# Two hybrid layers on one core: how the merges get their operands, and how the first units of a layer are ordered

### What is the reference?

```python
h = rmsnorm(x, norm_g); proj = h @ w_in            # all columns of all mixers, z and gates
y_i = mixer_i(...) * silu(z_i)                     # i = 0, 1, 2 (SSD of layer 2: gate and norm of its own)
branch_i = y_i @ w_branch_i                        # 512 (SSD: 1024) -> 1024 channels
merged = sum_i sigmoid(gate_pre_i) * branch_i
x = x + merged @ w_out
```

### Which lines change?

- Plan: the branch-0 units of all g come first, then branches 1 and 2 by g. In layer 2 those of g 0 to 2 use the two narrow weight slots.
- Layer 2, branch 0: its product with silu(z) is made in 512-token pieces in blocks 4 to 6 of RWKV (`EARLY`), the sigmoid by exp, log, exp on ScalarE, two products on GpSimd.
- The other operands are made one by one, one for each unit step. Branch 2 is read where the mixer left it; its store and reload are dropped. The last group norm of RWKV is done in the merge steps.
- Gates: sigmoid(x) is written as (1 + tanh(x/2))/2, the factor 1/2 goes into the operands, and the product with the PSUM bank becomes (gate + 1) * bank.
- The first four units after norm1 and norm2 run together, k-tile by k-tile, in four banks. The weights of the first units are split in norm1 beside the sums, ahead of the scaled tiles. The squares of norm1 are summed by TensorE alone; the sums of norm2 and final2 are taken beside the last out unit, the last square in two halves.

```diff
         for g in range(4):
-            for i in range(3):
+            self.branch_tiles(1, g, 0, "w_branch0", 4)
+        for g in range(4):
+            for i in (1, 2):
                 self.branch_tiles(1, g, i, f"w_branch{i}", 4)
...
+def pe_group(k, e, units):
...
+    for kk in range(KD):
+        for u, view in zip(units, views):
...
+            for n, (a, b) in enumerate(PRODUCTS):
+                op = e.matmul(view, w[:, a, kk, :], k.src[u.src][:, b, kk, half_cols(u.n)], start=kk + n == 0,
+                              stop=kk == KD - 1 and n == 2)
...
+GROUPED = [(kind, (i, n)) for kind in ("u", "sk") for i in range(2) for n in range(HALVES)]
...
-            e.activation(gate, gate, ACT.Sigmoid).then_inc(*k.up("gate_sigmoid", layer, n))
+            e.activation(gate, gate, ACT.Tanh, scale=0.5).then_inc(*k.up("gate_tanh", layer, n))
...
-            e.tensor_tensor(to, ps, room.gate[:, n % 3, half_cols(half)], ALU.mult).then_inc(*k.up("dense_vector", u.n_unit))
+                op = e.scalar_tensor_tensor(out=to, in0=gate, scalar=1.0, in1=ps, op0=ALU.add, op1=ALU.mult)
...
+    opening = k.plan.splits[0] if name == "norm1" else ()
+    for i in opening[:2]:
+        act_weights(k, e, i)
...
+EARLY = {4: (0, 1, 2), 5: (3, 4, 5), 6: (6, 7)}
...
+def act_early_gate(k, e, pieces):
+
+    s = k.merge[2]
+    steps = (("exp", ACT.Exp, -1.0, 0.0), ("log", ACT.Ln, 1.0, 1.0), ("sigmoid", ACT.Exp, -1.0, k.log_half))
+    for n, (name, function, scale, bias) in enumerate(steps):
+        for p in pieces:
...
+            e.activation(s.early_z[p], s.early_z[p], function, scale=scale, bias=bias).then_inc(*k.up("rw_scalar", "early_" + name, p))
...
+def merge_steps(layer):
...
+    units = [("branch", (layer, g, 0, t, half)) for g in range(4) for t in range(2) for half in range(HALVES)]
+    last = [([], [], ("out", (layer, KD - 1, 0, 1)))]
+    if layer == 1:
+        units = [("gate", (1, P * n, 0, half)) for n in (22, 23) for half in range(HALVES)] + units
+        loads = [[(0, 0), (0, 1)], [(0, 2)], [(0, 3)], [(2, 0), (2, 1)], [(2, 2), (2, 3), (1, 0), (1, 1)], [(1, 2), (1, 3)]]
+        made = [[x] for x in [(0, kk) for kk in range(4)] + [(2, kk) for kk in range(4)] + [(1, kk) for kk in range(4)]]
+    else:
+        loads = [[(1, 0), (1, 1), (2, 0), (2, 1), (2, 2), (2, 3), (1, 2), (1, 3)], [], [], [], [(1, 4)], [(1, 5)], [(1, 6)], [],
+                 [(1, 7)]]
+        made = [["norm"], [(1, 0), "mean"], [(1, 1), "square"], ["affine", (1, 2)], [(1, 3)], [(2, 0)], [(2, 1)], [(2, 2)],
+                [(2, 3)], [(1, 4)], [(1, 5)], [(1, 6)], [(1, 7)]]
```

More of the change, by code:

```diff
@@ L295, in __init__ @@
         self.gate_turn = {u: n for n, u in enumerate(gates)}
+        self.last_gate = {layer: max(u.n_unit for u in self.units if u.kind == "gate" and u.key[0] == layer) for layer in (1, 2)}
         self.gate_before = {u: gates[n - 2] for n, u in enumerate(gates) if n >= 2}
@@ L487, in weights, with operand @@
         return self.slots[t.slot][:, :, 0:t.kt * t.ncol].rearrange("p s (k n) -> p s k n", k=t.kt)
+    def operand(self, src, s, kk, n):
+        if src == "branch20":
+            return self.merge[2].first[n][:, s, kk, :]
+        return self.src[src][:, s, kk, half_cols(n)]
     def staged(self, t, half):
@@ L553, in pe_units, with act_weights, pool_weights @@
         yield
+def act_weights(k, e, i):
+    t = k.plan.tiles[i]
+    if t.before is not None:
+        e.wait_ge(*k.at("dense", k.plan.tiles[t.before].last))
+    for half in range(2):
+        e.wait_ge(*k.at(f"weights_in{t.stages[half]}", i, half))
+        ks = slice(half * t.kt // 2, (half + 1) * t.kt // 2)
+        e.activation(k.weights(t)[:, 0, ks, :], k.staged(t, half), ACT.Copy).then_inc(*k.up("weight_high", i, half))
+def pool_weights(k, e, i):
+    t = k.plan.tiles[i]
+    for half in range(2):
+        ks = slice(half * t.kt // 2, (half + 1) * t.kt // 2)
+        w = k.weights(t)
+        e.wait_ge(*k.at("weight_high", i, half))
+        e.tensor_tensor(w[:, 1, ks, :], k.staged(t, half), w[:, 0, ks, :], ALU.subtract).then_inc(*k.up("weight_low", i, half))
 def act_units(k, e):
@@ L559, in act_units @@
     for u in k.plan.units:
[L560 to L567, removed]
+        for i in k.plan.splits.get(u.n_unit, ()) if u.n_unit else ():
+            act_weights(k, e, i)
         for s in range(u.steps - 1):
@@ L652, in act_units @@
             e.wait_ge(*k.at("dense_pool", "sum", layer, d, 2, half))
-            e.activation(k.h[:, 0, d, half_cols(half)], k.merge[layer].total[:, total_room(d, half), :], ACT.Copy).then_inc(
+            e.activation(k.h[:, 0, d, half_cols(half)], k.merge[layer].total[2 * d + half], ACT.Copy).then_inc(
                 *k.up("merged_high", layer, d, half))
@@ L754, in dve_units @@
             n, d = gate_tile(u), 2 * g + t
-            e.wait_ge(*k.at("gate_sigmoid", layer, n))
-            if layer == 2 and i == 1:
+            e.wait_ge(*k.at("gate_tanh", layer, n))
+            rooted = layer == 2 and i == 1
+            if rooted:
                 if half == 0:
@@ L788, in pool_units @@
     for u in k.plan.units:
[L789 to L796, removed]
+        for i in k.plan.splits.get(u.n_unit, ()) if u.n_unit else ():
+            pool_weights(k, e, i)
         for s in range(u.steps - 1):
@@ L813, in pool_units @@
             e.wait_ge(*k.at("merged_high", layer, d, half))
-            e.tensor_tensor(k.h[:, 1, d, half_cols(half)], k.merge[layer].total[:, total_room(d, half), :],
+            e.tensor_tensor(k.h[:, 1, d, half_cols(half)], k.merge[layer].total[2 * d + half],
                             k.h[:, 0, d, half_cols(half)], ALU.subtract).then_inc(*k.up("dense_pool", "merged", layer, d, half))
@@ L863, in sp_gate @@
     if n >= 3:
-        m = n - 3
-        e.wait_ge(*k.by_vector("branch", layer, m // 6, m // 2 % 3, m % 2, 1))
+        g, i, t = gate_place(n - 3)
+        e.wait_ge(*k.by_vector("branch", layer, g, i, t, 1))
     e.dma_start(k.merge[layer].gate[:, n % 3, :], gates[row:row + P, :]).then_inc(*k.landing(f"gate_in{n % 3}", layer, n))
@@ L958, in plan_rooms @@
     s.sq, s.mean = s.scaled[:, 0], s.scaled[:, 1]
[L960 to L971, removed]
+    plan_merge_rooms(k)
     k.norm = {}
@@ new lines, in pe_square_sum @@
+def pe_square_sum(k, e, name, kk, part=None):
+    s, first = k.norm[name], SUMMED[name] - 1
+    e.wait_ge(*(k.at("square_added", name, kk) if kk == first > 0 else k.at("square", name, kk, part)))
+    for n in range(HALVES) if part is None else (part,):
+        if kk == first:
+            view, before = k.ring.take(("norm", name, n), ("norm_scalar", name, "log", n))
+            if before is not None:
+                e.wait_ge(*k.at(*before))
+        op = e.matmul(k.bank("norm", name, n), k.ones, (s.sum if kk == first else summand(s, name, kk))[:, half_cols(n)],
+                      start=kk == first, stop=kk == KD - 1)
+    op.then_inc(*k.up("square_sum", name, kk, part) if part is not None else k.up("square_sum", name, kk))
@@ L1027, in pe_norm @@
 def pe_norm(k, e, name):
-    s = k.norm[name]
     for kk in range(KD):
         yield norm_steps(name)
[L1031 to L1038, removed]
-        op.then_inc(*k.up("square_sum", name, kk))
+    if name in AFTER_OUT.values():
+        pe_square_sum(k, e, name, KD - 1, 1)
+    else:
+        for kk in range(SUMMED[name] - 1, KD):
+            pe_square_sum(k, e, name, kk)
     yield 0
@@ L1092, in pool_norm @@
         yield norm_steps(name)
+    for i in k.plan.splits[0] if name == "norm1" else ():
+        pool_weights(k, e, i)
     yield 0
@@ L2886, in pe_rwkv @@
     yield 0
-    for part in range(3):
-        pe_group_norm(k, e, NB - 1, part)
 def pe_group_norm(k, e, blk, part):
@@ L2972, in act_rwkv @@
     yield 0
-    for part in range(3):
-        act_group_norm(k, e, NB - 1, part)
 def act_group_norm(k, e, blk, part):
@@ L3130, in dve_rwkv @@
     yield 0
-    for part in range(3):
-        dve_group_norm(k, e, NB - 1, part)
 def dve_group_norm(k, e, blk, part):
@@ new lines, in act_early_high, with pool_early_gate @@
+def act_early_high(k, e, pieces):
+    s = k.merge[2]
+    for p in pieces:
+        e.wait_ge(*k.at("rw_pool", "early_gated", p))
+        e.activation(s.first[p % 2][:, 0, p // 2, :], s.early_y[p], ACT.Copy).then_inc(*k.up("rw_scalar", "early_high", p))
+def pool_early_gate(k, e, pieces):
+    s = k.merge[2]
+    for p in pieces:
+        e.wait_ge(*k.at(f"early_y{p}"))
+        e.wait_ge(*k.at(f"early_z{p}"))
+        e.tensor_tensor(s.early_y[p], s.early_y[p], s.early_z[p], ALU.mult).then_inc(*k.up("rw_pool", "early_product", p))
+    for p in pieces:
+        e.wait_ge(*k.at("rw_pool", "early_product", p))
+        e.wait_ge(*k.at("rw_scalar", "early_sigmoid", p))
+        e.tensor_tensor(s.early_y[p], s.early_y[p], s.early_z[p], ALU.mult).then_inc(*k.up("rw_pool", "early_gated", p))
@@ new lines, in pool_early_low @@
+def pool_early_low(k, e, pieces):
+    s = k.merge[2]
```

(111 more changed lines are left out.)

297 lines of the change are left out of this document (192 added, 105 removed).

### What does the profiler show before the change?

The page is one execution under the profiler, slowest core; times in us unless marked ns, Lnnn a source line. Parts: engine busy times, 40 slices in busy tenths (PEclk is TensorE's granted clock), DMA queues, the critical chain, the costliest instruction groups (busy, mean ns, idle before and its releaser), DMA issues.

```text
span 3223.4 us, 48432 instructions
## 1 busy us (share of the span) xinstructions
PE 2839.9 (88%) x20418; PEld 1547.1 (48%) x20418; DVE 1482.3 (46%) x2425; ACT 1165.3 (36%) x2067; POOL 1046.8 (32%) x917
## 2 busy tenths in 40 slices
PE   3899997898988869989888999889999999975998
PEld 1563464474445624435544445444444666651443
DVE  8761513214984432121477554453366544433322
ACT  3213323335773344232577422122144212114321
POOL 3213311111110027432577335667222111102651
PEclk8899997898999979989999999799999999987999
DMA  3632210120121064312000211122022010016432
GB/s 119 106 87 97 73 43 22 38 79 14 59 92 40 31 231 160 122 46 98 18 24 26 74 43 53 62 76 85 33 79 82 29 38 32 29 66 220 152 105 83
DMA packets 123513, 238.94 MB, mean 74 GB/s; under 512 B 15968, under 2 KB 37088, under 8 KB 123296
## 3 DMA queue, kind: packets, MB, share of 16 engines
q1 hardware_dynamic: 102560, 198.09, 19.2%
q10 hardware_dynamic: 20736, 37.76, 3.2%
HBM read 166.99 MB, written 67.63 MB: 73 GB/s over the span
## 4 chain that ended last, share of the span: by engine, by line
PE 55%; DVE 8%; ACT 6%; POOL 3%; DMA 2%; issue 1%; SPq 0%; DVEq 0%; POOLq 0%; ACTq 0%
PE bank L542 39%; DVE arena L2202 1%; PE bank L545 1%; PE bank L2803 1%; DVE arena L2210 1%; PE bank L2796 1%; PE bank L1791 1%; ACT arena L2181 1%; PE bank L2355 1%; PE bank L1773 1%; DVE arena L3300 1%; PE bank L2365 1%; POOL arena L2610 1%; ACT arena L3286 1%; PE bank L2786 1%
## 5 line engine op out<-in xcount | busy, mean ns | idle before, releaser
L542 PE MATMUL bank<-arena 128*128 128x512 bf16 (+2 forms) x8208 | 1864.9, 386 | 151.9 <-POOL arena L3319 62.9
L542 PEld LDWEIGHTS bank<-arena 128*128 128x128 bf16 (+2 forms) x8208 | 794.1, 98 | 1177.4 <-issue 160.5
L795 POOL TENSOR_TENSOR arena<-arena 128x512 bf16<-128x512 f32 (+2 forms) x364 | 484.8, 1354 | 1281.2 <-ACT arena L567 1281.1
L585 ACT ACTIVATE arena<-bank 128x512 f32<-128x512 f32 x144 | 85.5, 593 | 548.1 <-PE bank L542 539.4
L567 ACT ACTIVATE arena<-arena 128x512 bf16<-128x512 f32 (+2 forms) x364 | 204.5, 613 | 15.5 <-DMA arena<-in_dense 15.3
L773 DVE TENSOR_TENSOR arena<-bank,arena 128x512 f32<-128x512 f32 x96 | 65.1, 690 | 148.6 <-PE bank L542 116.4
L545 PE MATMUL bank<-arena 128*128 128x256 bf16 (+1 forms) x1152 | 122.7, 268 | 0.0
L2202 DVE TENSOR_SCALAR arena<-arena 128x512 f32<-128x512 f32 x72 | 57.4, 825 | 140.3 <-ACT arena L2167 140.0
L545 PEld LDWEIGHTS bank<-arena 128*128 128x128 bf16 x1152 | 109.7, 97 | 13.0
L1324 DVE TENSOR_TENSOR arena<-arena 128x16 f32<-128x16 f32 (+9 forms) x182 | 104.7, 575 | 6.4
L808 POOL TENSOR_TENSOR arena<-arena 128x512 f32<-128x512 f32 x64 | 81.9, 1285 | 77.5 <-DVE arena L773 77.5
(11 more groups left out here) (392 smaller groups left out, 3782.3 us busy)
## 6 DMA issues: line engine op xcount, KB each, us to landing
arena<-in_dense SPq DMA_DIRECT2D x356, 256.0 KB, 2.9
arena<-gates_second SPq DMA_DIRECT2D x40, 512.0 KB, 4.6
gates_first<-arena ACTq DMA_DIRECT2D x72, 256.0 KB, 2.0
arena<-gates_first SPq DMA_DIRECT2D x36, 512.0 KB, 4.6
gates_second<-arena ACTq DMA_DIRECT2D x72, 256.0 KB, 2.1
arena<-in_xT SPq DMA_DIRECT2D x16, 512.0 KB, 4.8
arena<-y_second SPq DMA_DIRECT2D x16, 512.0 KB, 4.3
y_first<-arena SPq DMA_DIRECT2D x3, 2048.0 KB, 7.1
```

The lines of the kernel that those rows point to most:

```text
L542: op = e.matmul(out, w[:, a, own, u.m0:u.m0 + u.mw], src[:, b, kk, half_cols(u.n)], start=kk + n == 0, stop=kk == u.kt - 1 and n == 2)
L585: e.activation(k.gate_out[:, slot, :], ps, ACT.Copy).then_inc(*done)
L795: e.tensor_tensor(w[:, 1, ks, :], k.staged(t, half), w[:, 0, ks, :], ALU.subtract).then_inc(*k.up("weight_low", i, half))
```

### How long did it take before?

| | us |
|---|---|
| median of 3 runs | 3223.62 (3221.78 to 3226.75) |
| the profiled execution's own time | 3224.6 |
| its span in the profile | 3223.4 |
| TensorE matmul busy | 2839.9 (88%) |
| VectorE, ScalarE, GpSimd busy | 1482.3, 1165.3, 1046.8 |
| mean granted TensorE clock | 0.938 of full |

### What was predicted before the run?

Matmuls were taken to bound the kernel almost everywhere, with TensorE starving at four places. The terms 42 + 25 + 12 + 8 + 3 - 5 gave 85 us saved, so 3138 us, with 3095 to 3185 in 8 cases of 10.

### Did it help?

Faster: a run takes 3.2% less time than it did.

The change made the kernel faster: 3120.78 us (median of four runs, 3114.73 to 3122.08) against 3222.7 us for the kernel before beside it, a ratio of 0.9679 (95% interval 0.9662 to 0.9696), some 102 us less. The profiled execution has a span of 3120.8 us and a mean granted clock of 0.952 (0.938 before).

What follows compares the result with a forecast made beforehand.

Steps and rivals of the forecast that it cites:

- second merge: Layer 2's merge after RWKV: 59.95 us of TensorE idle time, blamed on serial operand rounds behind loads; about 42 us saved.
- first merge: Merge after sparse attention: 33.97 us of TensorE idle time, twelve operand rounds remain against sixteen branch-0 units; about 25 us saved.
- second norm: Around the second norm: grouped first units work while their operands arrive; about 12 us saved.
- opening: First 80 us of the kernel: grouped units help, but VectorE, busy 69.56 us, binds; only about 8 us saved.
- earlier square sums: Sums of squares taken earlier: some 3 us more saved.
- loss in RWKV: RWKV stage: early gating adds ScalarE and GpSimd work where TensorE is busy 372.42 of 400 us; about 5 us lost.
- the way that was named for a slower kernel: Early gating delays three RWKV blocks some 15 us each, ScalarE's rounds keep merge idle time: about 3235 us; slower, chance 0.05.

### Why was the prediction right, and where its terms were off?

The forecast was 3138 us (3095 to 3185), 85 us less than before; measured were 3120.8 us, 102 us less. Direction and range held. The forecast was a sum of six terms, second merge 42, first merge 25, second norm 12, opening 8, earlier square sums 3, loss in RWKV 5; the trace shows 51.0, 24.2, 7.8, 18.7, no gain and no loss in their place.

**Main cause.** TensorE no longer stands idle in the two merges. Its waits there fell from 32.8 to 12.5 us and from 58.6 to 14.0 us, the first merge became 24.2 us shorter and the second 51.0: three quarters of the gain. The operations that make an operand last as long as before (silu 1040 ns, product 1763, high half 1109). Work was moved, and loads began sooner; there is hardly less work. With the operands made in one batch, not one beside each unit, the kernel took 3139.1 us, and TensorE stood 24.3 us in one piece in the first merge.

**The first merge, forecast 25 us, was right in size and in mechanism.** The forecast spread the rounds of the operands (silu, product, halves) over units that can run already. 24.2 us came; the batch returned 16.3 of them. Sigmoid in place of tanh returned 9, because silu and sigmoid need a table load of 1283 ns at each change and nine more fell into this merge.

**The second merge, forecast 42 us, gave 51.0, and the reason given was half wrong.** The forecast named the serial rounds of silu, product and halves as the cause of the idle time, and the loads that these stand behind only in passing. With TensorE held until the last group norm and four operands were done, the kernel took 3125.1 us, some 5 us more than the changed kernel, which the noise hides. With the loads of the merge also put behind that group norm and a store of the mixer's output, as the kernel before had them, it took 3138.1 us, the wait for the first operands went from 13.8 to 28.8 us, and the stage from 303.9 to 322.6. The operands in one batch added 3.5 us to the stage on top of that, and 8.5 us by themselves. So the largest part that was found is the chain ahead of the first round: the loads behind the mixer's own round trip. These three together returned 28.5 of the 48.7 us by which this stage was longer before (346.3 us) than in four traces that leave it as the change made it (297.6 on average). Some 20 us were not returned by any combination that was run, and their cause is open. They are nearly all waits of TensorE (58.6 us before, 39.4 us with all three put back). The kernel before also loaded fourteen pieces of weights between the store and the first operand, which took 12.7 us; the table loads of the sigmoid cost 7 us by themselves in this merge; and the order of the branches and the three rooms that the kernel before loaded its operands into were changed too. None of these was run together with the three.

**The second norm, forecast 12 us, was right.** The forecast let the first four units work while the scaled tiles arrive. 7.8 us show in the profiled run, 6.7 to 13.3 against all traces that leave this stage alone; with the units one by one the stage was 9 to 16 us longer than in the runs that leave it alone.

**The earlier square sums, forecast 3 us, show no gain.** No run put them back. In the trace the pause from the last unit to the next layer's first unit went from 11.4 to 7.9 us and that from the last unit to the end of the kernel from 20.7 to 17.0, but 4.6 us of sums that had stood in each pause now stand between the matmuls of that unit, where TensorE has no gap to fill.

**The opening, forecast 8 us, was mis-sized: it gave 18.7.** The step was "VectorE is busy 69.56 of 80 us, so VectorE binds". VectorE's share did not fall (69.33 us), but the same 80 us then held other work: S5's preparation had moved into them (27.0 us of its largest group, not 21.5). Two things were missed. First, TensorE was what S5 waited for in the kernel before: its first unit began at 56.6 us, behind weights that were split last, and it had no gap from there to S5's transposes. With the weights split late S5 began at 113.7 us, with the units one by one at 111.2, against 102.3. Only in the changed kernel does VectorE set TensorE's start, which waits at 36.9 us for the first tile that VectorE made. Second, VectorE's busy time was not a fixed amount of work. Its operations on 128x16 elements take 0.17 us alone, but many of them 1 to 2 us beside wide GpSimd additions, and the change took those additions away from beside them: the first scaled tile came at 30.3 us, not 35.9. Five idle GpSimd additions put back moved it to 41.0 us and S5 to 110.4; the whole time of that kernel, 3129.0 us, can't be told from the changed kernel's. The three parts overlap: taken back one at a time they return 11.4, 8.9 and 8.1 us, together more than 18.7. A share of busy time that contains blocked time looks like work.

**The loss in RWKV, forecast 5 us, is not there.** The stage took 364.6 us in the profiled run against 360.2 before, but the same code took 358.6 to 364.6 in nine traces, 360.6 on average. GpSimd's busy time in that window rose from 48.41 to 75.59 us and ScalarE's from 79.80 to 94.86 without making the stage longer, so the way that was named for a slower kernel, early gating that holds up the RWKV chain, did not come about.

### What carries over to other kernels?

When an engine stands at a stage boundary, follow the chain to the very first load of the next stage, since a store, a wait and a load in a row can cost more than the arithmetic behind them (18.7 us of a stage here, against 3.5 to 8.5 for the order of the operands); then make the operands one by one between units that can run already, and keep the functions that alternate on ScalarE in one table. Before calling an engine binding because it is busy, look whether its small operations take the time that they take elsewhere. And before explaining five microseconds of a stage, look at what the same stage takes in another run.

### What did the runs show of the hardware?

VectorE's 128x16 operations take 0.17 us alone. Beside wide GpSimd operations many of them take 1.0 to 2.3 us each, so one that is held lasts about as long as the GpSimd operation (1.1 us for a half of weights, 2.4 us for a 128x1024 addition in the kernel before). The Trainium skill says of this, in "SBUF — State Buffer", section "Who interferes with whom", that VectorE with two SBUF inputs, or in a two-port mode, and GpSimd share one pair of ports, and that the one that comes second waits for the whole instruction of the other. The traces agree: 1.08 us beside the halves of weights, 2.2 us beside the additions.

A table load takes 1283 ns and the next activation follows at once: in the run with sigmoid a load began at 1146.11 us, 0.02 us behind the activation before it, and the next activation at 1147.40. The first merge grew by about 1 us for each load. The Trainium skill gives some 2.66 us for a switch, the load and a drain, in "ScalarE: Activation LUTs", section "What ACT_TABLE_LOAD costs". Nothing of the drain shows here, and for this kernel the measurement decides.

The mean granted clock rose where the idle time went, 0.73 to 0.93 in the window of the second merge and 0.83 to 0.96 in that of the first. The dense matmuls became faster with it, from 417 to 390 ns on average in the same windows and from 412 to 389, so a part of what the waits cost had been slower matmuls around them.
